# Query stages in two channel halves, and raw weight buffers freed one by one during attention

## What was changed

The attention output and MLP 1's result are copied, unstacked, gated and squared in two halves of four channel tiles, each with events and PSUM banks of its own. VectorE gates a half with two broadcast operations of 128x256 instead of one operation for each channel tile. The last four units are reordered so that one half is complete two units earlier. The mean squares take the first half's four tiles directly in TensorE, and VectorE adds only the second half's. The first product of MLP 1 waits for two channel tiles. The root's table is loaded before the copies. Of the raw places, six of eight over the split slots and two of three over the keys are free earlier.

```diff
@@ -94,7 +94,7 @@
     order = list(w1[0])
     for c in range(1, MC):
         order += w1[c] + w2[c - 1]
-    return order + w2[MC - 1]
+    return order + [("w2", MC - 1, kp, half) for half in range(2) for kp in range(2)]
 
 
 MLP1_ORDER = mlp1_units()
@@ -103,7 +103,9 @@
 
 
 PLACE_STEPS = {"own": [-UNITS] * 6, "ada": [U_V] * 4, "g": [U_V + 1] * 3, "x": [U_V + 2] * 3, "tmp": [U_V + 2] * 3,
-               "h": [U_OUT] * 7, "w": [U_OUT] * 8, "keys": [U_OUT + 4] * 3, "probs": [U_OUT + 6]}
+               "h": [U_OUT] * 7, "w": [U_K + 5, U_K + 6, U_K + 7, U_OUT] * 2, "keys": [U_K + 4, U_K + 6, U_OUT],
+               "probs": [U_OUT + 6]}
+SCORES_READ = [3, 5, 7]
 SPLIT_UNITS = list(range(U_Q)) + list(range(U_K, U_OUT))
 RAW_UNITS = [u for u in range(UNITS) if u not in SPLIT_UNITS]
 PLACES = [(kind, n) for kind, steps in PLACE_STEPS.items() for n in range(len(steps))]
@@ -202,14 +204,16 @@
             ev.append(("values", p - 3))
     ev += [("unit", U_OUT), ("unit", U_OUT + 1), ("turn", PAIRS - 1), ("values", PAIRS - 2),
            ("unit", U_OUT + 2), ("unit", U_OUT + 3), ("values", PAIRS - 1)]
-    ev += [("unit", U_OUT + s) for s in range(4, 8)] + [("out_sum",), ("norm", 3)]
+    ev += [("unit", U_OUT + s) for s in range(4, 8)] + [("sum", "out", 0), ("sum", "out", 1), ("norm", 3)]
     for n in range(len(MLP1_ORDER)):
         ev.append(("unit", U_MLP1 + n))
+        if n == len(MLP1_ORDER) - 2:
+            ev.append(("sum", "mlp", 0))
         for step, lag in (("hidden_copy", 1), ("hidden", 2), ("hidden_relu", 3)):
             what = MLP1_ORDER[n - lag] if n >= lag else ("",)
             if what[0] == "w1" and what[2] == 3:
                 ev.append((step, what[1]))
-    return ev + [("mlp_sum",), ("norm", 4)]
+    return ev + [("sum", "mlp", 1), ("norm", 4)]
 
 
 EVENTS = schedule()
@@ -507,12 +507,15 @@
                 elif kind in ("x", "tmp"):
 
                     sp.wait_ge(hq_done, 4)
-                elif kind in ("h", "w"):
+                elif kind == "h":
 
                     sp.wait_ge(units_done, U_OUT)
+                elif kind == "w":
+
+                    sp.wait_ge(units_done, U_OUT - SPLITS + PLACES[place][1] % SPLITS + 1)
                 elif kind == "keys":
 
-                    sp.wait_ge(s_mm, PAIRS)
+                    sp.wait_ge(s_mm, SCORES_READ[PLACES[place][1]])
                 elif kind == "probs":
 
                     sp.wait_ge(o_mm, PAIRS)
@@ -726,9 +729,12 @@
                 dst = claim(("ms", n))
                 if n == 3:
                     keep_busy(4, 7)
-                pe.wait_ge(sums_done, 2 * (n - 3) + 2)
-                for k in range(KT // 4):
-                    mm = pe.matmul(dst[:, 0:NQ], ONES[:, :], SQQ[:, k, :], start=(k == 0), stop=(k == KT // 4 - 1))
+                pe.wait_ge(sq_done, 3 * KT + 2 * (n - 3) + 1)
+                for k in range(HALF):
+                    pe.matmul(dst[:, 0:NQ], ONES[:, :], SQQ[:, k, :], start=(k == 0), stop=False)
+                pe.wait_ge(sums_done, n - 2)
+                for k in (HALF, HALF + 1):
+                    mm = pe.matmul(dst[:, 0:NQ], ONES[:, :], SQQ[:, k, :], start=False, stop=(k == HALF + 1))
                 mm.then_inc(ms_done, 1)
                 if n == 3:
                     keep_busy(3, 7)
@@ -835,7 +841,7 @@
                         if kq == 0:
                             claim(("hidden", c))
                         if c == 0:
-                            pe.wait_ge(hs_done, 2 * kq // HALF + 1)
+                            pe.wait_ge(hs_done, min(kq + 1, 3))
                         wide_unit(u, bank(("hidden", c)), HS, 2 * kq, kq == 0, kq == 3)
                     else:
                         _, c, kp, half = what
@@ -900,12 +906,11 @@
                     dst = claim(("hidden_sum", c))
                     pe.wait_ge(*freed(("hidden", c)))
                     unstack(dst, lambda j: CC[:, c % 2, j * P:(j + 1) * P], 4, hid_mm)
-                elif what in ("out_sum", "mlp_sum"):
-                    kind = "out" if what == "out_sum" else "mlp"
-                    dst = claim((what,))
-                    for half in range(2):
-                        pe.wait_ge(*freed((kind, half)))
-                    unstack(dst, lambda j: CC[:, j // 4, j % 4 * P:(j % 4 + 1) * P], 8, sum_mm)
+                elif what == "sum":
+                    kind, half = ev[1:]
+                    dst = claim((kind + "_sum", half))
+                    pe.wait_ge(*freed((kind, half)))
+                    unstack(dst, lambda j: CC[:, half, j * P:(j + 1) * P], 4, sum_mm)
 
 
         @block.scalar
@@ -1062,11 +1067,12 @@
                 act.activation(ROOTQ[:, :], bank(("ms", n))[:, 0:NQ], ACT.Sqrt, bias=EPSC[:, 0:1], scale=1.0 / D)\
                     .then_inc(act_free, 1)
 
-            def sums(kind, halves):
-
-                act.wait_ge(units_done, U_MLP1 if kind == "out" else UNITS)
-                for half in range(halves):
-                    act.activation(CC[:, half, :], bank((kind, half)), ACT.Copy).then_inc(act_free, 1)
+            def sums(kind, half):
+
+                if kind == "mlp":
+                    act.wait_ge(hid_mm, MC - 1 + half)
+                act.wait_ge(units_done, (U_MLP1 if kind == "out" else UNITS) - (1 if kind == "out" else 2) * (1 - half))
+                act.activation(CC[:, half, :], bank((kind, half)), ACT.Copy).then_inc(act_free, 1)
 
             act.wait_ge(par_in, 16)
             act.activation(CT[:, 0, :], PAR[:, PC_C:PC_C + 16], ACT.Exp, scale=-1.0).then_inc(silu_e, 1)
@@ -1114,8 +1120,8 @@
                     c = ev[1]
                     if c >= 2:
                         act.wait_ge(hid_mm, c - 1)
-                    elif c == 0:
-                        act.wait_ge(sum_mm, 1)
+                    else:
+                        act.wait_ge(sum_mm, c + 1)
                     act.wait_ge(units_done, U_MLP1 + MLP1_ORDER.index(("w1", c, 3)) + 1)
                     act.activation(CC[:, c % 2, :], bank(("hidden", c)), ACT.Copy).then_inc(act_free, 1)
                 elif what == "hidden_relu":
@@ -1127,12 +1133,11 @@
                     act.wait_ge(*freed(("hidden_sum", c)))
                     act.activation(GS[:, 4 * c:4 * c + 4, :], R4[:, c % 2, :].rearrange("p (j n) -> p j n", j=4),
                                    ACT.Square).then_inc(gs_done, 1)
-                elif what == "out_sum":
-                    sums("out", 2)
-
-                    act.activation(EPSC[:, 1:2], EPSC[:, 0:1], ACT.Sqrt)
-                elif what == "mlp_sum":
-                    sums("mlp", 1)
+                elif what == "sum":
+                    if ev[1:] == ("out", 0):
+
+                        act.activation(EPSC[:, 1:2], EPSC[:, 0:1], ACT.Sqrt)
+                    sums(*ev[1:])
 
 
         @block.vector
@@ -1391,51 +1396,55 @@
                     ins = dve.tensor_copy(dst_of(hh), src(hh))
                 ins.then_inc(dve_free, 1)
 
-            def residual_queries(use, gate, n):
-                dve.wait_ge(sum_mm, n)
-                if n == 1:
+            def residual_queries(kind, half, gate, n):
+
+                ks = slice(half * HALF, (half + 1) * HALF)
+                use = (kind + "_sum", half)
+                dve.wait_ge(sum_mm, 2 * n + half + 1)
+                if n == 0:
                     dve.wait_ge(hq_done, 4)
-                for k in range(KT):
-                    ins = dve.scalar_tensor_tensor(XQ[:, k, :], bank(use)[:, k * NQ:(k + 1) * NQ],
-                                                   ADA[:, 1, 0, gate + k:gate + k + 1], XQ[:, k, :], ALU.mult, ALU.add)
-                    if k % HALF == HALF - 1:
-                        ins.then_inc(xq_done, 1)
-
-            def over_tokens(cols):
-
-                return free(cols, [[1, KT], [0, NQ]])
+                gates = free(ADA[:, 1, 0, gate + half * HALF:gate + half * HALF + 1], [[1, HALF], [0, NQ]])
+                dve.tensor_tensor(TQ[:, ks, :], bank(use)[:, 0:256].rearrange("p (j n) -> p j n", j=HALF), gates, ALU.mult)\
+                    .then_inc(dve_free, 1)
+                dve.wait_ge(*freed(use))
+                dve.tensor_tensor(XQ[:, ks, :], XQ[:, ks, :], TQ[:, ks, :], ALU.add).then_inc(xq_done, 1)
 
             def norm_queries(n):
 
 
+                def over_tokens(cols, first, last):
+
+                    return free(cols[:, first:first + 1], [[1, last - first], [0, NQ]])
+
+                def inv(count):
+                    return free(INVQ[:, 0:NQ], [[0, count], [1, NQ]])
+
+                terms = AM[:, 3, 0, :] if n == 3 else PAR[:, PC_FG:PC_FG + KT]
+
+                def scaled(half):
+                    ks = slice(half * HALF, (half + 1) * HALF)
+                    dve.tensor_tensor(TQ[:, ks, :], XQ[:, ks, :], over_tokens(terms, ks.start, ks.stop), ALU.mult).then_inc(tq_done, 1)
+
+                dve.wait_ge(xq_done, 2 * (n - 2))
+                scaled(0)
                 dve.wait_ge(sq_done, 3 * KT + 2 * (n - 3) + 2)
```

(63 more changed lines are left out.)

## The program it belongs to

```python
h = modulate(rmsnorm(x, norm1_g[1]), sh1, sc1)
hc = modulate(rmsnorm(ctx, norm1_g[1]), csh1, csc1)
y, yc = neighbourhood_attention_mixer(h, hc, attn_qkv_w[0], attn_rpb[0], attn_out_w[0], with_ctx_queries=False)
x = x + gt1 * y
x = x + gt2 * squared_relu_mlp(modulate(rmsnorm(x, norm2_g[1]), sh2, sc2), mlp_w1[1], mlp_w2[1])
return rmsnorm(x, final_g)          # squared_relu_mlp: square(relu(h @ w1)) @ w2
```

## Baseline

| | |
|---|---|
| time, median of 3 | 729.11 us (728.24 to 809.71) |
| profiled execution | 728.63 us |
| its span, slowest core (all cores) | 726.7 us (721.4 to 726.7) |
| TensorE matmul, VectorE, ScalarE busy | 96%, 64%, 37% |
| DMA in slices of 18.2 us from 563 us on | 287, 133, 45, 168, 327, 336, 321, 327, 67 GB/s |
| granted clock 634 to 652, 652 to 715, 715 to 726.7 us | 0.91, 1.00, 0.69 |
| first matmul of MLP 1, last landing of a weight | 647.8 us, 714.3 us |
| DMA from 634 to 652 us | 323 GB/s |
| 128x512 copy from PSUM: ScalarE, VectorE | 0.60 us, 0.69 us |
| 128x256 operation in SBUF: VectorE, ScalarE | 0.42 us, 0.42 us |
| one MLP 1 chunk of 8 units with its unstacking, TensorE | 8.05 us |

### Its profile

How to read it: one execution, slowest core, us unless ns; L and a number is a source line. 1 busy time by engine, 2 the same in 40 slices (tenths; PEclk the granted TensorE clock), 3 DMA queues, 4 the chain that set the end, 5 groups by cost and what they waited for, 6 DMA issues and landing times.

```text
span 726.7 us, 9823 instructions; the slowest of 8 cores (721.4 to 726.7 us)
## 1 busy us (share of the span) xinstructions
PE 700.4 (96%) x3670; PEld 588.4 (81%) x3670; DVE 465.2 (64%) x777; ACT 270.5 (37%) x456; POOL 98.8 (14%) x82
## 2 busy tenths in 40 slices
PE   9689999999999799999999999999999999999994
PEld 5578999999999699999999999999998688643342
DVE  4569999999969976778757875775642443320002
ACT  5323323243535512553245424554342542221110
POOL 0002433313002200220012100220010310000000
PEclk9899999999999899999999999999999999999998
DMA  8998777888527766466658996833278941599991
GB/s 241 325 316 279 201 217 224 263 225 247 176 73 206 207 191 199 133 190 202 200 178 252 273 289 200 254 124 119 84 223 297 287 133 45 168 327 336 321 327 67
DMA packets 42958, 156.61 MB, mean 216 GB/s; under 512 B 4768, under 2 KB 5152, under 8 KB 42784
## 3 DMA queue, kind: packets, MB, share of 16 engines
q1 hardware_dynamic: 42768, 155.24, 69.9%
q0 software_dynamic: 144, 0.75, 0.3%
HBM read 155.71 MB, written 0.26 MB: 215 GB/s over the span
## 4 chain that ended last, share of the span: by engine, by line
PE 82%; DVE 6%; DMA 5%; SPq 4%; issue 1%; ACT 1%; POOL 0%; DVEq 0%; ACTq 0%
PE ps L754 62%; PE ps L793 7%; PE ps L775 5%; DVE ada_products L1158 3%; SPq L534 3%; DMA raw_w<-wts 3%; DMA ada_tiles<-adas 2%; PE ps L799 2%; DVE w_lo L1144 1%; PE ps L667 1%; PE ps L867 1%; PE ps L698 1%; PE ps L851 1%; SPq L519 1%; PE ps L857 0%
## 5 line engine op out<-in xcount | busy, mean ns | idle before, releaser
L1158 DVE CUSTOM_DVE_ANT_0 ada_products<-ada_tiles,silu_rows 128x1024 f32<-128x1024 f32 x128 | 184.2, 1439 | 5.1 <-DMA ada_tiles<-adas 2.3
L754 PE MATMUL ps<-h_hi,w_hi 128*128 128x442 f32 (+1 forms) x480 | 175.4, 368 | 0.1
L754 PE MATMUL ps<-h_hi,w_lo 128*128 128x442 f32 (+1 forms) x480 | 174.3, 366 | 0.0
L754 PE MATMUL ps<-h_lo,w_hi 128*128 128x442 f32 (+1 forms) x480 | 173.9, 365 | 0.0
L925 ACT ACTIVATE w_hi<-raw_own 128x1024 fp32r<-128x1024 f32 x105 | 109.6, 1051 | 117.5 <-PE ps L754 108.5
L1144 DVE TENSOR_TENSOR w_lo<-raw_own,w_hi 128x1024 fp32r<-128x1024 f32 (+2 forms) x105 | 128.0, 1221 | 16.2 <-ACT w_hi L925 15.7
L754 PE MATMUL ps<-g_hi,w_hi 128*128 128x440 f32 x320 | 117.4, 367 | 2.9 <-ACT g_hi L1005 2.9
L754 PE MATMUL ps<-g_lo,w_hi 128*128 128x440 f32 x320 | 116.8, 365 | 1.7 <-POOL g_lo L591 1.7
L754 PE MATMUL ps<-g_hi,w_lo 128*128 128x440 f32 x320 | 117.0, 366 | 0.0
L754 PEld LDWEIGHTS ps<-h_hi,w_hi 128*128 128x128 f32 x480 | 90.3, 189 | 8.5 <-issue 1.5
L754 PEld LDWEIGHTS ps<-h_lo,w_hi 128*128 128x128 f32 x480 | 90.5, 189 | 7.2
(11 more groups left out here) (189 smaller groups left out, 679.5 us busy)
## 6 DMA issues: line engine op xcount, KB each, us to landing
raw_own<-wts SPq DMA_DIRECT2D x120, 512.0 KB, 5.6
ada_tiles<-adas SPq DMA_DIRECT2D x80, 512.0 KB, 5.1
ada_pe<-adas SPq DMA_DIRECT2D x16, 512.0 KB, 18.4
raw_w<-wts SPq DMA_DIRECT2D x16, 512.0 KB, 19.4
raw_h<-wts SPq DMA_DIRECT2D x14, 512.0 KB, 16.5
raw_ada<-wts SPq DMA_DIRECT2D x12, 512.0 KB, 9.4
raw_g<-wts SPq DMA_DIRECT2D x9, 512.0 KB, 12.8
raw_x<-wts SPq DMA_DIRECT2D x9, 512.0 KB, 17.3
```

The source lines that it names most:

```text
L754: mm = pe.matmul(dst[:, 0:tok], narrow(split, u)[:, k, :], act_[:, k, 0:tok], start=(k == 0 and pass_ == 0), stop=(k == KT - 1 and pass_ = ...
L1158: dve.tensor_tensor_reduce(JUNK[:, :], AR[:, n % ADA_SLOTS, :], CB[:, cond, :], 1.0, 0.0, ALU.mult, ALU.add, ACC[:, cond, tile:tile + 1]). ...
```

## Measured

Change in run time: -0.67%.

The changed kernel takes 724.16 us against 729.11 us; the ratio is 0.9933, with a 95% interval of 0.9918 to 0.9947. It is 0.7% faster, about 4.9 us. Both sets of runs hold one near 809 us, in a slower state of the chip; the ratio leaves such runs out. In the profiled executions the slowest core's span fell from 726.7 to 721.9 us, the mean of the eight cores from 724.3 to 720.45 us.

A forecast was written before the change was run, and what follows sets the result against it. The prediction took TensorE to bound the kernel where the change acts, with a serial chain between engines behind its last matmul. Tail 1.9 + weights 1.9 + stage 0.7 = 4.5 us; 729.1 - 4.5 = 724.6 us, range 721.6 to 727.2.

The forecast's parts named there:

- the stage between the attention output and MLP 1: After attention: the 1.3 us copy wait goes, but filler and more mean-square matmuls leave hardly anything; counted as 0.7 us saved.
- waiting for weights: TensorE's waits for weights: eight loads, 4.2 MB, can start while the queue is slow, so 1.9 us of waiting goes.
- the tail behind the last weight matmul: Last weight matmul to root: 4.1 us in place of 7.0; the first half's unstacking gives 1.0 back, net 1.9 saved.
- a clock gain: Stage after attention: the clock, at half speed in part of the filler, might stay up without the idle; up to 1.5 us.
- The argument about order: Stage after attention: 4.44 us of filler stands behind the unstacking, then six mean-square matmuls, not two, about 1.1 us more.
- The strongest way to a slower kernel: Clock at half speed in the filler stays there into MLP 1 for another 10 us, costing over 5 us; near 730 us.

## Review

### Why the prediction was right, and where its steps were not

The forecast was 724.6 us, with 721.6 to 727.2; the time was 724.16. It was a sum of three savings: 0.7 us in the stage between the attention output and MLP 1, 1.9 us of waiting for weights, and 1.9 us in the tail behind the last weight matmul. Measured on the slowest cores they were 2.2, 3.1 and 1.4 us. Two terms were too small and one too large, and the slowest core of the changed kernel reached these stages 1.9 us later than that of the kernel before; so it is partly luck that the sum came so close.

**The main cause.** The time fell by two savings, one in the serial work and the clock around MLP 1, one in the waiting for weights in it. Copying, unstacking and gating in two halves takes serial work and idle out of the two query stages (from the attention output to MLP 1: 9.87 to 7.68 us; behind the last weight matmul: 11.16 to 8.57 us, on the slowest cores), and part of this is a higher granted clock of TensorE. Freeing the buffers earlier moves the weight stream from 26 to 211 GB/s during 25 us of attention, so weights are complete some 12 us earlier and MLP 1 does not wait for them. With the buffers alone the kernel took 726.99 us (ratio 0.9957), with the halves alone 727.85 us (0.9971), with both 724.16 us (0.9933). Each ratio is against the kernel before in the same series of runs. In these times the two add up: 0.43% and 0.29% alone, 0.67% together. Averages over the cores show that they also help each other. MLP 1 waited 1.1 us for weights in the kernel before and 2.6 us with the halves alone (66.7 to 70.6 us, where it takes 65.86 with both), and the earlier buffers take away whichever of these there is. The mean span of the cores, over all executions that the ratios use, fell by 1.9 us with either alone and by 4.6 us with both; the last compares two series of runs.

**The tail, expected to save 2.9 us less 1.0 given back: right, but for a part that is the clock.** From the last weight matmul to the root it took 4.4 us in place of 7.1, so 2.7 us went. The two mean-square matmuls in it were forecast to fall from 1.10 to 0.6 us, for which the prediction gave no reason, and they fell to 0.67. They are the same two in both kernels. Around them the granted clock was 0.50 in the kernel before, where TensorE had idled 3.11 us, and 1.00 in the changed one, where it had idled 0.96 us. So 0.4 of the 2.7 us come with the clock. The unstacking that now stands ahead of the last unit costs 1.2 us: moved behind that unit, MLP 1 went from 65.86 to 64.64 us with the same tail, since TensorE idles 0.85 us there for the second copy anyway. The net gain is 1.4 us and not 1.9.

**The wait for weights, sized at 1.9 us: the term was too small.** The wait list was taken as the whole price. With earlier buffers alone, MLP 1 takes 64.64 us on every core; the slowest core of the kernel before took 67.77, so weights cost it 3.13 us (1.1 us on the average of the cores, but the slowest one sets the time). The timeline of TensorE in the kernel before shows why a list of waits says 1.9:

```profile
707.04 2.10 PE L793 MATMUL ps<-raw_w,g_queries 128*64 128x512 f32 x8
710.70 1.08 PE L793 MATMUL ps<-raw_w,g_queries 128*64 128x512 f32 x4 [1.55 <-DMA raw_w<-wts]
711.99 1.08 PE L793 MATMUL ps<-raw_w,g_queries 128*64 128x512 f32 x4 [0.22 <-DMA raw_w<-wts]
713.24 2.30 PE L793 MATMUL ps<-raw_w,g_queries 128*64 128x512 f32 x8 [0.16 <-DMA raw_w<-wts]
```

In an unbroken run of the same kernel four units take 3.43 us from start to start (668.55 to 671.98 us), 0.86 us each. Here the starts are 710.70, 711.99 and 713.24: 1.29 and 1.25 us apart, so each broken unit costs 0.4 us, of which the idle column shows about 0.2. The rest is counted as busy: a unit's matmuls last 1.08 us from their first start to their last end, but in the unbroken run the next unit starts after 0.86 us, and in the broken one nothing overlaps those last 0.22 us. The Trainium skill, DMA: Bandwidth & Descriptors, Specifications, gives a limit of about 358 GB/s from HBM for a core. The traces agree for long stretches: between 634 and 690 us it was 323 to 339 GB/s in the kernel before and 329 to 331 in the changed one. They do not for short ones: 375 GB/s over 2 us on a core of the kernel before, and 376 over 4 us with the halves alone. The change did not make the full stream faster; it began it earlier.

**The stage between the attention output and MLP 1, counted as 0.7 us: this step failed.** It was argued that the filler matmuls and four more mean-square matmuls would give nearly all back, with a clock gain only as a possibility. The stage lost 2.2 us on the slowest cores and 1.1 us on the two where the clock had not fallen before. The argument about order was right: TensorE is now busy in it from end to end, and 4.5 us of the 7.7 are filler. What was counted too low is the clock: the idle was what let it fall. With the idle of 1.28 us put back into the changed kernel, the stage took 9.0 us on five cores and 10.7 us on three, where the granted clock fell to 0.5 (1.2 GHz of 2.4) in the filler. So the new order of work with idle and low clock is 0.8 us longer than the old one (10.7 against 9.87), the idle gives 1.3 us, and the clock gives 1.7: 9.87 + 0.8 - 1.3 - 1.7 = 7.7 us. The first two are the small gain that was argued; the third was counted at a fraction and came in full. Without that idle the clock fell on none of 24 cores (three kernels, one profiled execution of each). The strongest way to a slower kernel, a clock that stays low into MLP 1, did not occur: the granted clock of the slowest core was 1.00 from 634 to 712 us.

**What ran against it.** Stage, MLP 1 and tail together are 2.2 + 1.9 + 2.6 = 6.7 us shorter from the slowest core of before to the slowest core of after, but its span is 4.8 us shorter. That core finished the keys of attention at 625.0 us, the other at 623.2. In the profiled executions that moment lay between 621.8 and 624.3 us on the cores before and between 622.8 and 625.0 after. It scatters as much in kernels that differ only behind it, so it is not shown to come from the change. The longer record speaks for chance: over all executions that the ratios use, the mean span of the cores fell by 4.6 us, and the three stretches account for 4.4. In the two profiled executions, averaged over the cores, the account is 1.9 us from the stage, 2.5 from the tail, 0.1 lost in MLP 1 (1.1 us of waiting gone, 1.2 us of unstacking come in) and 0.5 lost ahead of it: 3.9 us in all, the difference of the mean spans.

### What to carry to other kernels

When a stage is shortened ahead of a stretch that a full DMA queue feeds, begin the transfers earlier in the same change; otherwise the stretch waits for the same landings and gives part of the gain back, here 1.5 of 4.4 us averaged over the cores. Read the price of late weights from the start-to-start distance of the matmuls against an unbroken run, not from the wait list alone. Before putting work of a half ahead of the last product, see whether the engine idles behind it anyway: with this work moved there, MLP 1 took 1.2 us less and the tail no more.

### What the runs showed of the hardware

An idle of TensorE of only 1.28 us, followed by 2 us of small matmuls (128x64), was enough for the granted clock to fall to 0.5 on 11 of 24 cores, and on the others the same instructions kept 1.0. The first eight filler records behind it took 4.44 us where the clock fell and 2.75 us where it did not. In the kernel before, the low clock cost only 1.06 us of the stage (9.87 against 8.81 us), because TensorE waits for the mean squares behind the filler when the clock stays up: they begin 3.12 us after the filler's start in place of 4.27 us; in the changed kernel nothing waits behind the filler and the same fall cost 1.7 us. In the tail an idle of 3.11 us stood ahead of two mean-square matmuls in the two kernels without the halves, and these took 1.08 to 1.09 us on 15 of 16 cores; in the four kernels with the halves, where the idle was at most 0.96 us, they took 0.66 to 0.68 us on 28 of 32.

The Trainium skill, TensorE: Matmul & The Clock Gate, part 1, "What's actually happening", says that the clock has two states, half and full, and that the gate looks at activity in a rhythm that does not follow the kernel, so the same program changes over at different points. The trace agrees: in steps of 2 us from 640 us on, the granted clock was 0.76, 0.50, 0.89 and 1.00 on one core of the kernel before and 1.00 in all four on another, and cores that run one program fell into two groups.
